# The first modulation in a half and two quarters, and the sums of the modulation rides in four column groups

### What does this kernel compute?

```python
for i in range(DEPTH):                               # DEPTH = 2
    mods = (jax.nn.silu(c) @ ada_w[i] + ada_b[i]).reshape(bsz, 9, D_MODEL)   # ada_w[i]: 1024 x 9216
    h = _modulate(x, mods, 0)                        # x * (1 + mods[1]) + mods[0]
    y = _swiglu(h, ffn_w_in[i, 0], ffn_w_out[i, 0])  # 1024 -> 2 x 2816 -> 1024
    x = _layer_norm(ALPHA * x + 0.5 * mods[:, 2, None, :] * y, ln_g[i, 0], ln_b[i, 0], dtype)
    h = _modulate(x, mods, 1)
    ...
    x = _layer_norm(ALPHA * x + mods[:, 5, None, :] * y, ln_g[i, 1], ln_b[i, 1], dtype)
    h = _modulate(x, mods, 2)
    y = _swiglu(h, ffn_w_in[i, 1], ffn_w_out[i, 1])
    x = _layer_norm(ALPHA * x + 0.5 * mods[:, 8, None, :] * y, ln_g[i, 2], ln_b[i, 2], dtype)
```

### What does the change do?

- The opening comes in a half (tiles of channels 0 to 3) and two quarters (4 and 5; 6 and 7). `x` is loaded and transposed in two halves. In the quarters TensorE multiplies the last row's data itself, so VectorE has seven steps there.
- The first iteration of the first phase is written out tile by tile: each product is issued as its part of `h` exists. Extra matmuls whose results nobody reads stand among them (`boot_idle`, `boot_busy`).
- Phases 0 and 6 begin their rides in the second iteration, where phases 2 and 11 did; these now begin in the first.
- A ride's sum goes to four groups of 32 columns of the array, with the ones as the stationary operand, in the middle of the iteration. It gives a row of 128 in each group; VectorE copies the rows, and at the phase's end TensorE turns them into columns.
- The last LayerNorm's gain and shift rows are loaded after the last weights, not before them.

```diff
+BOOT_K0 = [0, 4, 6, 8]
+BOOT_DVE = [8, 7, 7]
+BOOT_BASE = [0, 7, 13]
...
-    for m, (n, layer, start) in enumerate(((0, 0, 0), (1, 0, 0), (2, 0, 1), (6, 1, 0), (7, 1, 0), (8, 1, 0), (11, 1, 1))):
+    for m, (n, layer, start) in enumerate(((0, 0, 1), (1, 0, 0), (2, 0, 0), (6, 1, 1), (7, 1, 0), (8, 1, 0), (11, 1, 0))):
...
+                            if s == 2:
+                                gather(ph, i - 1)
                             ride(ph, i, s)
...
+                    if ride is not None and ph.ada is not None and s == 2:
+                        gather(ph, ph.iters - 1)
                     if ride is not None and nxt is not None and nxt.ada is not None and nxt.ada.start == 0 and s < 4:
                         ride(nxt, 0, s)
...
+            def boot_load(q, row):
+                k0, k1 = BOOT_K0[q], BOOT_K0[q + 1]
+                src = ada[0, row, :, 0:2 * D].rearrange("p (m c) -> p m c", m=2)[:, :, k0 * P:k1 * P]
+                if q == 0:
+                    b, dst = row, boot[row][:]
+                else:
+                    b = (q - 1) * 4 + row // 2
+                    dst = boot[b][:, (row % 2) * HM:(row % 2 + 1) * HM]
+                    if row == 0 and q == 1:
+                        sp.wait_ge(S.ada_step, 4)
+                    elif row == 0:
+                        sp.wait_ge(S.acc_out_ready, 1)
+                sp.dma_start(dst.rearrange("p (m c) -> p m c", m=2), src).then_inc(S.boot_loaded[b], 16)
...
+            for row in range(4):
+                boot_load(0, row)
+            x_load(0)
...
-            for k in range(2 * KT):
-                if k == 14:
-                    sp.wait_ge(S.acc_out_ready, 1)
-                elif k >= 7:
-                    sp.wait_ge(S.ada_step, k - 6 - k // 15)
-                two = ada[0, k % KT, :, 0:2 * D].rearrange("p (m h c) -> p m h c", m=2, h=2)
-                sp.dma_start(boot[k % 7][:].rearrange("p (m c) -> p m c", m=2), two[:, :, k // KT, :]).then_inc(S.boot_loaded[k % 7], 16)
...
+            for row in range(4, 8):
+                boot_load(0, row)
+            load(phases[0], 0, 0)
+            load(phases[0], 0, 1)
+            x_load(1)
+            for row in range(8):
+                boot_load(1, row)
+            load(phases[0], 0, 2)
+            load(phases[0], 0, 3)
+            for row in range(8):
+                boot_load(2, row)
...
+                if ph is phases[-1]:
+                    sp.wait_ge(S.g_ready, phases[n - 1].p0 + 2 * phases[n - 1].iters)
...
-                if nxt is phases[-1]:
-                    sp.wait_ge(S.g_ready, ph.p0 + 2 * ph.iters)
-                    for h in range(2):
-                        for dst, src in ((last_gain(h), ln_g), (last_shift(h), ln_b)):
-                            row = src[LAYERS - 1, 2:3, h * HM:(h + 1) * HM]
-                            sp.dma_start(dst, row.to_broadcast([P, HM])).then_inc(S.fin_in, 16)
+            for h in range(2):
+                for dst, src in ((last_gain(h), ln_g), (last_shift(h), ln_b)):
+                    row = src[LAYERS - 1, 2:3, h * HM:(h + 1) * HM]
+                    sp.dma_start(dst, row.to_broadcast([P, HM])).then_inc(S.fin_in, 16)
...
+            def boot_h(q):
+                ks = range(BOOT_K0[q], BOOT_K0[q + 1])
+                act.wait_ge(S.xt_done, ks[-1] + 1)
+                for k in ks:
+                    act.wait_ge(S.norm_done, k + 1)
+                    nc.scalar.activation(h_hi[:, k, :], x[:, k, :], ACT.Identity, bias=B[:, 0, k:k + 1],
+                                         scale=A[:, 0, k:k + 1]).then_inc(S.h_hi_done, 1)
+                for k in ks:
+                    if k >= 2:
+                        act.wait_ge(S.h_ready, k - 1)
+                    nc.scalar.activation(h32[k % 2][:], x[:, k, :], ACT.Identity, bias=B[:, 0, k:k + 1],
+                                         scale=A[:, 0, k:k + 1]).then_inc(S.h32_done, 1)
...
-            for s in range(4):
-                convert(phases[0], 0, s)
-            make_h(0)
...
+            for k in range(4):
+                x_across(k)
+            convert(phases[0], 0, 0)
+            convert(phases[0], 0, 1)
+            boot_h(0)
+            for k in range(4, KT):
+                x_across(k)
+            convert(phases[0], 0, 2)
+            convert(phases[0], 0, 3)
+            boot_h(1)
+            boot_h(2)
...
             def ride_ada(ph, i, s):
                 ride = i + ph.ada.ride0
                 for k in (2 * s, 2 * s + 1):
-                    ada_steps(ride + 2, k, ada_raw[s][:, k % 2, :], HM, (S.ada_loaded[s], ride * 16 + 16))
+                    ada_steps(ride + BOOT_Q, ride * (KT - 1) + BOOT_STEPS, k, ada_raw[s][:, k % 2, :], k, KT - 1,
+                              (S.ada_loaded[s], ride * 16 + 16))
...
+            def boot_steps(q, rows):
+                for k in rows:
+                    if q == 0:
+                        w, width, arrived = boot[k][:], D, (S.boot_loaded[k], 16)
+                    else:
+                        b = (q - 1) * 4 + k // 2
+                        w, width, arrived = boot[b][:, (k % 2) * HM:(k % 2 + 1) * HM], HM, (S.boot_loaded[b], 48)
+                    ada_steps(q, BOOT_BASE[q], k, w, k, BOOT_DVE[q] - 1, arrived, width)
+
+            def copy_rows(ph, i):
+                if isinstance(i, int) and i < ph.ada.start:
+                    return
+                dve.wait_ge(S.ada_reduced, i + ph.ada.ride0 + BOOT_Q + 1)
+                nc.vector.tensor_copy(mod_rows[:, bass.ds(i * P, P)], ps[:, ROW_BANK, 0:P]).then_inc(S.rows_copied, 1)
...
             boot_columns(0)
-            for g in range(2, KT):
-                boot_step(KT + g)
-                if g in (4, 5, 6):
-                    low_parts(0, g - 4)
-            convert(phases[0], 0, 0)
+            convert(phases[0], 0, 1)
+            low_parts(0, 0)
+            low_parts(0, 1)
+            boot_steps(1, range(0, 4))
+            low_parts(0, 2)
+            low_parts(0, 3)
+            boot_steps(1, range(4, 7))
+            convert(phases[0], 0, 2)
             boot_columns(1)
-            for k in range(3, KT):
-                low_parts(0, k)
-                if k in (4, 5, 6):
-                    convert(phases[0], 0, k - 3)
-            for s in range(4):
-                ride_ada(phases[0], 0, s)
-            drive(dve, convert, finish, end, after, ride_ada, mixer_tail)
+            convert(phases[0], 0, 3)
+            boot_steps(2, range(0, 4))
+            low_parts(0, 4)
+            low_parts(0, 5)
+            boot_steps(2, range(4, 7))
...
+            boot_columns(2)
+            low_parts(0, 6)
+            low_parts(0, 7)
+            drive(dve, convert, finish, end, after, ride_ada, mixer_tail, copy_rows)
...
-            def reduce_boot(h):
-                pe.wait_ge(S.acc_out_ready, h + 1)
-                for k in range(KT):
-                    at = (k // HT) * KT + h * HT + k % HT
-                    ins = nc.tensor.matmul(ps[:, 7, at:at + 1], acc_out[:, k * P:(k + 1) * P], one[:], start=True, stop=True)
+            def reduce_boot(q):
+                k0, n = BOOT_K0[q], BOOT_K0[q + 1] - BOOT_K0[q]
+                column = lambda k: (k // n) * KT + k0 + k % n
+                if q > 0:
+                    b = (q - 1) * 4 + 3
+                    pe.wait_ge(S.boot_loaded[b], 48)
+                    pe.wait_ge(S.norm_done, k0)
+                    for k in range(2 * n):
+                        nc.tensor.matmul(ps[:, 7, column(k):column(k) + 1], boot[b][:, HM + k * P:HM + (k + 1) * P], c_silu[:, KT - 1:KT],
+                                         start=k == 0, stop=False, skip_group_check=True)
+                pe.wait_ge(S.acc_out_ready, q + 1)
+                for k in range(2 * n):
+                    ins = nc.tensor.matmul(ps[:, 7, column(k):column(k) + 1], acc_out[:, k * P:(k + 1) * P], one[:],
+                                           start=q == 0 and k == 0, stop=k == 2 * n - 1, skip_group_check=True)
                 ins.then_inc(S.ada_reduced, 1)
...
+            def boot_high(s, ks):
+                pe.wait_ge(S.w_lo_done, s + 1)
+                for k in ks:
+                    pe.wait_ge(S.h_hi_done, k + 1)
+                    nc.tensor.matmul(ps[:, s, :], w_hi[s][:, k, :], h_hi[:, k, :], start=k == 0, stop=False)
+                    nc.tensor.matmul(ps[:, s, :], w_lo[s][:, k, :], h_hi[:, k, :], start=False, stop=False)
+
+            def boot_low(s, ks):
+                for k in ks:
+                    pe.wait_ge(S.h_ready, k + 1)
+                    ins = nc.tensor.matmul(ps[:, s, :], w_hi[s][:, k, :], h_lo[:, k, :], start=False, stop=k == KT - 1)
+                if ks[-1] == KT - 1:
+                    ins.then_inc(S.unit_done, 1)
...
+            def boot_idle(times):
+                for _ in range(times):
+                    nc.tensor.matmul(ps[:, 2, 0:P], ident[:], ident[:], start=True, stop=True)
...
+            def boot_busy(times):
```

(146 more changed lines are left out.)

65 lines of the change are left out of this document (32 added, 33 removed).

### Where does the old version spend its time?

The page is one execution under the profiler, slowest core; times in us unless marked ns, Lnnn a source line. Parts: engine busy times, 40 slices in busy tenths (PEclk is TensorE's granted clock), DMA queues, the critical chain, the costliest instruction groups (busy, mean ns, idle before and its releaser), DMA issues.

```text
span 2213.3 us, 30410 instructions
## 1 busy us (share of the span) xinstructions
PE 2142.6 (97%) x10505; PEld 1781.8 (81%) x10505; DVE 1206.1 (54%) x1868; ACT 811.8 (37%) x1104; POOL 234.6 (11%) x230
## 2 busy tenths in 40 slices
PE   2999999999998999999999999999999999999998
PEld 2888888878887888888888888878888878888876
DVE  5656565555557656654633533567667555333334
ACT  3332222364535321222532222376666535322222
POOL 0000000241203000001300000141111122000002
PEclk7999999999999999999999999999999999999999
DMA  7666662333324757643334632332222123323321
GB/s 279 209 183 182 189 187 82 106 98 86 95 87 131 218 169 216 196 145 90 96 95 123 180 95 79 92 114 68 61 68 66 43 64 89 90 85 109 100 80 68
DMA packets 403012, 266.33 MB, mean 120 GB/s; under 512 B 9320, under 2 KB 361992, under 8 KB 402952
## 3 DMA queue, kind: packets, MB, share of 16 engines
q1 hardware_dynamic: 402952, 265.57, 40.2%
HBM read 263.37 MB, written 2.19 MB: 120 GB/s over the span
## 4 chain that ended last, share of the span: by engine, by line
PE 90%; DVE 3%; ACT 2%; issue 2%; DMA 1%; POOL 1%; SPq 1%; POOLq 0%; DVEq 0%; ACTq 0%
PE ps L1383 25%; PE ps L1385 25%; PE ps L1384 25%; PE ps L1398 1%; PE ps L1399 1%; PE ps L1589 1%; PE ps L1496 1%; PE ps L1630 1%; PE ps L1404 1%; PE ps L1423 1%; PE ps L1611 1%; PE ps L1558 1%; PE ps L1622 1%; PE ps L1543 1%; ACT w_hi L562 1%
## 5 line engine op out<-in xcount | busy, mean ns | idle before, releaser
L771 DVE TENSOR_TENSOR w_lo<-raw,w_hi 128x1024 fp32r<-128x1024 f32 (+2 forms) x384 | 435.7, 1136 | 779.6 <-ACT w_hi L562 779.1
L562 ACT ACTIVATE w_hi<-raw 128x1024 fp32r<-128x1024 f32 (+2 forms) x384 | 371.7, 969 | 1162.9 <-PE ps L1385 1094.6
L1383 PE MATMUL ps<-h_hi,w_hi 128*128 128x512 f32 x1744 | 689.0, 395 | 1.9 <-ACT q_sig L635 1.4
L1385 PE MATMUL ps<-h_hi,w_lo 128*128 128x512 f32 x1744 | 679.6, 390 | 0.0
L1384 PE MATMUL ps<-h_lo,w_hi 128*128 128x512 f32 x1744 | 678.7, 389 | 0.0
L1383 PEld LDWEIGHTS ps<-h_hi,w_hi 128*128 128x128 f32 x1744 | 327.5, 188 | 74.0 <-issue 3.1
L1385 PEld LDWEIGHTS ps<-h_hi,w_lo 128*128 128x128 f32 x1744 | 327.4, 188 | 69.5
L1384 PEld LDWEIGHTS ps<-h_lo,w_hi 128*128 128x128 f32 x1744 | 327.7, 188 | 67.3 <-issue 1.4
L1383 PE MATMUL ps<-g_hi,w_hi 128*128 128x512 f32 x704 | 276.5, 393 | 3.0 <-DVE x L803 3.0
L1385 PE MATMUL ps<-g_hi,w_lo 128*128 128x512 f32 x704 | 274.6, 390 | 0.0
L1384 PE MATMUL ps<-g_lo,w_hi 128*128 128x512 f32 x704 | 274.4, 390 | 0.0
(11 more groups left out here) (233 smaller groups left out, 2037.3 us busy)
## 6 DMA issues: line engine op xcount, KB each, us to landing
raw<-in_ffn_w_in_dram SPq DMA_DIRECT2D x176, 512.0 KB, 3.8
ada_raw<-in_ada_w_dram SPq DMA_DIRECT2D x128, 512.0 KB, 4.5
raw<-in_ffn_w_out_dram SPq DMA_DIRECT2D x64, 384.0 KB, 3.4
raw<-in_ffn_w_out_dram SPq DMA_DIRECT2D x64, 320.0 KB, 3.1
raw<-in_hgrn_w_in_dram SPq DMA_DIRECT2D x40, 512.0 KB, 3.7
raw<-in_na_w_qkv_dram SPq DMA_DIRECT2D x24, 512.0 KB, 3.6
boot<-in_ada_w_dram SPq DMA_DIRECT2D x16, 512.0 KB, 8.5
tab<-bias_rows SPq DMA_DIRECT2D x16, 256.0 KB, 3.7
```

What stands on the lines that cost most here:

```text
L562: nc.scalar.activation(w_hi[s][:, 0:ph.kt, :], raw[s][:, 0:ph.kt, :], ACT.Copy).then_inc(S.w_hi_done, 1)
L771: nc.vector.tensor_tensor(w_lo[s][:, 0:ph.kt, :], raw[s][:, 0:ph.kt, :], w_hi[s][:, 0:ph.kt, :].bitcast(F32), ALU.subtract).then_inc(S.w_l ...
L1383: nc.tensor.matmul(ps[:, bank, :], w_hi[s][:, k, :], a, start=start and k == 0, stop=False)
L1385: ins = nc.tensor.matmul(ps[:, bank, :], w_lo[s][:, k, :], a, start=False, stop=stop and k == ph.kt - 1)
```

### What were the times without the change?

| what | before |
| --- | --- |
| time, median of 3 | 2214.96 us (2214.01 to 2216.57) |
| profiled execution: time, span | 2215.02 us, 2213.3 us |
| busy TensorE, VectorE, ScalarE | 97%, 54%, 37% of the span |
| chain that ended last | TensorE 90%, VectorE 3%, ScalarE 2%, issue 2% |
| 0 to 20 us: TensorE busy, granted clock, DMA | 3.99 us, 1.00, 303 GB/s |
| 20 to 40 us | 5.21 us, 0.64, 389 GB/s |
| 40 to 60 us | 8.60 us, 0.50, 82 GB/s |
| 60 to 81 us | 21.00 us, 0.92, 193 GB/s |
| 2120 to 2160 us | 37.02 us, 0.96, 92 GB/s |

### Did it help?

The kernel now needs 1.8% less time.

The changed kernel takes 2172.82 us, the median of four runs (2172.45 to 2179.24), against 2215.77 us before: a ratio of 0.9818 with a 95% interval of 0.9806 to 0.983, so 42.9 us faster. The profiled run spans 2171.1 us after 2213.3. The slowest of the four, 2179.24 us, shows a mean granted clock of 0.994, the others 0.997 and 0.998.

The account below looks back on a forecast made before the run. The prediction took TensorE's large matmuls, following each other every 0.23 us almost without a gap, to bound the kernel. Its terms gave 2215 - 19 - 12 - 4 = 2180 us, range 2168 to 2194.

Parts of the forecast that it names:

- Opening: At the kernel's start: large matmuls begin near 26 us on half the modulation, first iteration ends near 62; 19 us saved.
- Rides: In 32 rides on TensorE: four column groups cut each from 0.95 to 0.25 to 0.5 us; net 12 us saved.
- End: At the kernel's end: TensorE's 3.0 us wait for weights queued behind LayerNorm rows, and the clock fall after; 4 us saved.
- three such places: Gaps and TensorE work other than large matmuls where the change saves: Opening 19 us, Rides 12, End 4.

### Why was the prediction right in the time and not in its terms?

2180 us were forecast, 2168 to 2194, and 2172.8 measured: 35 us of gain against 42.9. The main cause of the gain is the opening, 22.7 us by the traces and 21.8 when the old one was put back, and it was named as such. But the sum left out one term of 9 us, and gave too little to the opening and too much to the rides. That it came within 7.2 us is partly luck, since these errors stand against each other.

- **Opening, forecast 19 us: right in kind, too small.** Large matmuls were to start when half of the modulation is there and not all of it, with 64 of the 96 done before the last quarter, and so it is in the trace. They ended at 81.1 us before and 56.8 after, and 22.7 us are left of that behind one new wait of 1.44 us. With the old opening put back into the changed kernel it took 2194.6 us, 21.8 more. I had taken the middle between an end at full clock (57) and at half clock (67), and the end came at 57. The 64 matmuls that fill TensorE's old wait of 20.8 us are 14.5 us of work; the other 10 us of the earlier end were lost before mainly to 5.0 us of waits for `w_lo` and to half clock until 63.4 us, and neither stands behind the last sum any more. The matmuls that nobody reads were not the reason: without them the kernel took 2173.0 us, the same, though the first large matmuls ran at the half level until 29.5 us.
- **Rides, forecast 12 us net: too large.** I read from groups of half the columns that four groups would make a ride cost 0.25 to 0.5 us. By the length of an iteration it went from 0.95 to 0.58: the eight matmuls overlap as thought, but weight loads pause 0.35 us before them and 0.20 after. 32 times 0.37 us, less about 4 us for turning the rows at the phases' ends, is 8 us. With the old sums put back the kernel took 2184.7 us, 11.9 more. The trace of a run that was 10.5 us slower than the changed kernel's puts 7.6 us to the rides and 4.3 to a stretch at half clock at the 5th LayerNorm; 1.3 us go the other way, for a stretch at half clock in the attention that only the changed kernel had.
- **End, forecast 4 us: right.** TensorE's wait of 3.0 us behind the last LayerNorm's rows and the slow clock after it are gone, 4.7 us between the 5th and 6th LayerNorm's statistics. Alone in the kernel before, loading these rows last gave 3.4 us (2212.2 us).
- **The failed step: the forecast saw "three such places", and there was a fourth.** The later begin of the second feed-forward's rides takes a whole ride, 6 us of VectorE, from ahead of the attention's last residual sum. TensorE had stood 5.3 us for that sum, and its clock averaged 0.61 of full speed in the 9.5 us after. 8.9 us are gained there; alone in the kernel before, this part gave 2204.4 us, 11.3 less, about 2.4 of them from the last feed-forward, for a reason that isn't shown. The change to the rides' begin was in the diff, and the forecast put no time to it. The wait stood in TensorE's list of waits, but the line names the residual sum and not the ride that stood ahead of it in VectorE's queue.

By the traces the parts add up: 22.7, 7.6, 4.7 and 8.9 us, less 1.4 for the changed kernel's stretch at half clock in the attention, make 42.5, and the profiled spans differ by 42.2. The medians of the single runs (21.8, 11.9, 3.4 and 11.3) make 48.4; what they have too much is mostly the 4.3 us of half clock at the 5th LayerNorm and the 2.4 us in the last feed-forward.

### What carries over to other kernels?

For every wait on the bounding engine's list, look at what the engine that released it was doing just before: the instruction named may have been ready long ago and have stood behind work that isn't needed yet. Here moving such work by one iteration was worth the wait of 5.3 us and some 3.6 us of the slow clock behind it. Count what a small job costs on a saturated engine by the length of the loop with and without it and not by busy time, and count the change of shape at both ends if it uses another tiling of the array.

### What did the runs show of the hardware that I had not expected?

The granted clock falls to half in thin stretches of a kernel, but not in the same ones in each program. At the 5th LayerNorm the kernel before and the changed one kept the full clock; with the old sums put back 10.24 us were at half there, and without the extra matmuls 3.41. In the attention TensorE waits 2.39 us for `v_win` in both kernels; behind it the changed kernel had 3.41 us at half and the kernel before none. Each such stretch moved the time by 1.3 to 4.3 us, about as much as the smallest part of this change was worth.

At a kernel's start the windows view lists a granted clock of 1.00 that the rows don't bear out. The changed kernel's first 16 transposes of `x`, from 13.74 us, took 3.62 us, and the next 16, from 28.77, took 1.94; without the extra matmuls the large matmuls took 0.63 us each until 29.45 in a stretch listed as 1.00. The Trainium skill, TensorE: Matmul & The Clock Gate, What's actually happening, says that "the default state is throttled, and activity releases the throttle". These rows agree with it. The 1.00 for the first 20 us of the kernel before is of the same kind: its 32 transposes from 16.91 us took 6.35 us, where twice the later 1.94 would be 3.9. There the durations tell the clock.
